# Moving the modulation products of layer 1 from the middle to the end of each up-projection slot

### What is the reference?

```python
def modulation(cond, w, b):
    return jnp.split(jax.nn.silu(cond) @ w + b, 6, axis=-1)      # w is 1024 x 6144

def conv_ffn(h, w_up, w_conv, w_down):
    u = dwconv(h @ w_up, w_conv)                                 # w_up is 1024 x 5632
    val, gate = jnp.split(u, 2, axis=-1)
    return (jax.nn.silu(gate) * val) @ w_down

def reference(...):
    for i in range(DEPTH):                                       # DEPTH = 2
        sh1, sc1, gt1, sh2, sc2, gt2 = [m[:, None, :] for m in modulation(c, mod_w[i], mod_b[i])]
        csh1, csc1, cgt1, csh2, csc2, cgt2 = modulation(c_ctx, mod_w[i], mod_b[i])
        ...
        x = x + gt2 * conv_ffn(modulate(rms_norm(x, norm_ffn_g[i]), sh2, sc2),
                               ffn_up[i], ffn_conv[i], ffn_down[i])
        ...
    return rms_norm(x, final_g)
```

### What was edited?

In `FfnUp.pe` the call of `mod_products` moves out of the loop over the two column blocks. Before, it stood after the 24 matmuls of block m = 0 of a slot and ahead of the 24 of block m = 1; after, it stands behind both. The number of products, their operands, the bank, the plan of loads, and the turn at slot 20 are the same.

```diff
--- before.py
+++ after.py
@@ -1341,10 +1341,11 @@
                 split_matmuls(pe, by_seg(self.bank(i)), [
                     (wh[:, kk, m * P:m * P + P], wl[:, kk, m * P:m * P + P], hT[:, :, kk, :], lT[:, :, kk, :]) for kk in range(KD)],
                     frees=k.w_used.sem if m == 0 else None).then_inc(self.mm_done.sem, 1)
-                if m == 0 and self.mods is not None and 2 <= s < 18:
+            if self.mods is not None:
+                if 2 <= s < 18:
                     mod_products(k, pe, self.mods + s - 2)
-            if self.mods is not None and s == 20:
-                mod_turn(k, pe, mod_batch(self.mods // 2))
+                if s == 20:
+                    mod_turn(k, pe, mod_batch(self.mods // 2))
 
     def act(self, act):
         k, acc = self.k, self.acc
```

### What does the profiler show before the change?

The page is one execution under the profiler, slowest core; times in us unless marked ns, Lnnn a source line. Parts: engine busy times, 40 slices in busy tenths (PEclk is TensorE's granted clock), DMA queues, the critical chain, the costliest instruction groups (busy, mean ns, idle before and its releaser), DMA issues. The chain is left out here.

```text
span 1565.3 us, 30140 instructions
## 1 busy us (share of the span) xinstructions
PE 1426.8 (91%) x13235; PEld 1174.8 (75%) x13235; DVE 890.8 (57%) x1279; ACT 591.3 (38%) x937; POOL 113.2 (7%) x113
## 2 busy tenths in 40 slices
PE   3798999799998598999999999799999998799998
PEld 2566677677897286777778888588887778799998
DVE  3548634445463537555555312779685765688854
ACT  3223544212221325333343212444553553455534
POOL 0000000233232000000000000000002330000000
PEclk8899989799999798999999999899999998899999
DMA  9221100143415031556663232222243003366652
GB/s 318 85 86 54 55 28 28 43 154 119 138 58 164 29 107 54 161 163 187 184 165 108 81 108 68 78 81 91 83 134 108 1 1 135 108 188 182 180 178 108
DMA packets 170764, 172.24 MB, mean 110 GB/s; under 512 B 15270, under 2 KB 135946, under 8 KB 170634
## 3 DMA queue, kind: packets, MB, share of 16 engines
q1 hardware_dynamic: 169328, 169.33, 35.4%
q10 hardware_dynamic: 1306, 0.99, 0.2%
HBM read 169.26 MB, written 1.05 MB: 109 GB/s over the span
## 5 line engine op out<-in xcount | busy, mean ns | idle before, releaser
L619 PE MATMUL bank<-h,w_hi 128*128 128x512 f32 (+2 forms) x1032 | 360.3, 349 | 13.1 <-DVE h L1259 7.6
L306 DVE TENSOR_TENSOR w_lo<-w_raw,w_hi 128x2048 fp32r<-128x2048 f32 (+1 forms) x99 | 225.3, 2276 | 246.6 <-ACT w_hi L296 246.4
L622 PE MATMUL bank<-h,w_hi 128*128 128x512 f32 (+2 forms) x1032 | 350.8, 340 | 0.0
L623 PE MATMUL bank<-h,w_lo 128*128 128x512 f32 (+2 forms) x1032 | 350.5, 340 | 0.0
L296 ACT ACTIVATE w_hi<-w_raw 128x2048 fp32r<-128x2048 f32 (+1 forms) x99 | 187.9, 1898 | 236.9 <-PE bank L619 185.2
L619 PEld LDWEIGHTS bank<-h,w_hi 128*128 128x128 f32 (+1 forms) x1032 | 197.9, 192 | 51.6 <-issue 31.4
L637 DVE SCALAR_TENSOR_TENSOR acc<-bank,params,acc 128x510 f32<-128x510 f32 (+3 forms) x272 | 173.5, 646 | 95.1 <-ACT acc L1371 70.1
L622 PEld LDWEIGHTS bank<-h,w_hi 128*128 128x128 f32 (+1 forms) x1032 | 198.0, 192 | 23.0 <-issue 2.9
L623 PEld LDWEIGHTS bank<-h,w_lo 128*128 128x128 f32 (+1 forms) x1032 | 197.6, 192 | 21.9
L1371 ACT ACTIVATE acc<-bank,params 128x512 f32<-128x512 f32 (+1 forms) x88 | 49.3, 582 | 167.4 <-PE bank L623 65.7
L619 PE MATMUL bank<-h_hi,w_hi_hyb 128*128 128x512 f32 (+1 forms) x184 | 78.4, 426 | 12.6 <-DVE h_lo L594 5.0
(11 more groups left out here) (377 smaller groups left out, 2589.9 us busy)
## 6 DMA issues: line engine op xcount, KB each, us to landing
w_raw<-in_ffn_up SPq DMA_DIRECT2D x88, 512.0 KB, 5.3
w_raw<-in_mod_w SPq DMA_DIRECT2D x40, 1024.0 KB, 5.3
w_raw<-in_ffn_down SPq DMA_DIRECT2D x22, 1024.0 KB, 4.9
w_raw<-in_ssm_w_in SPq DMA_DIRECT2D x20, 1024.0 KB, 5.2
w_raw<-in_hyb_w_in SPq DMA_DIRECT2D x9, 1024.0 KB, 5.1
mod_early<-in_mod_w SPq DMA_DIRECT2D x8, 1024.0 KB, 11.2
w_raw<-in_ssm_w_out SPq DMA_DIRECT2D x8, 1024.0 KB, 4.8
w_raw<-in_hyb_w_in SPq DMA_DIRECT2D x8, 256.0 KB, 5.2
```

What stands on the lines that cost most here:

```text
L306: dve.tensor_tensor(lo, raw, hi.bitcast(F32), ALU.subtract).then_inc(k.lo_done.sem, 1)
L619: mm = pe.matmul(out, wh, xh, start=(start and n == 0), stop=False)
L622: pe.matmul(out, wh, xl, start=False, stop=False)
L623: mm = pe.matmul(out, wl, xh, start=False, stop=(stop and n == last))
```

### How fast was the old version?

| | before |
|---|---|
| median of 3 runs | 1568.87 us (1567.11 to 1569.1) |
| profiled execution, own time | 1567.11 us |
| span in its trace | 1565.3 us |
| TensorE busy | 1426.8 us, 91% |
| VectorE busy | 890.8 us, 57% |
| ScalarE busy | 591.3 us, 38% |
| GpSimd busy | 113.2 us, 7% |
| HBM read | 169.26 MB, 109 GB/s over the span |

### What happened to the run time?

Change in run time: +0.97%.

| | before | after |
|---|---|---|
| median | 1568.98 us (1567.11 to 1571.31, 4 runs) | 1582.49 us (1579.77 to 1584.63, 4 runs) |
| span of the profiled execution | 1565.3 us | 1585.4 us |
| TensorE busy in it | 1426.8 us | 1436.4 us |
| HBM read | 169.26 MB | 169.26 MB |

The kernel became slower: the ratio is 1.0097, 95% interval 1.0076 to 1.0118. On 1568.9 us that is 15.2 us (11.9 to 18.5); the medians of the table lie 13.5 us apart. All 16 executions of the changed kernel that are on record have a median of 1584.2 us (1579.77 to 1589.46), 15.2 us above the kernel before. The profiled execution took 1587.52 us by itself, so its trace shows somewhat more than the median has.

The account below looks back on a forecast made before the run. TensorE was taken as the limit in layer 0's first up-projection; 16 slots with a wait in every second one gave 8 x 1.25 = 10 us on top of 1569 us, so 1579 us, range 1573 to 1584.

Parts of the forecast that it names:

- What sets the end: First up-projection of layer 0: TensorE sets the pace, busy 25.00 of 25.00 us at granted clock 1.00; waits can't be won back.
- The cause: Slots of layer 0's first up-projection: products end 5.5 us later, freeing their staging buffer later; next weights queue behind its load.
- The threshold: From products' end to first use of the weights: 17.6 us before, 4.2 us to spare; 12.1 us after the move.
- The pattern: Over the 16 slots: a wait in every second slot, 8 waits, as each wait delays the following products too.
- the size of a wait: TensorE at a slot's start: chain of 13.3 us against 12.1 us available, about 1.2 us, summed as 8 x 1.25 us.
- the chain: Products' end to weights ready: modulation load, weights queued behind it, hi split, lo split; about 13.4 us, later taken as 13.3.
- the landing time: Load queue, modulation load's issue to start of the hi split: 8.8 us from 630.01, 8.9 us from 690.52.
- the slots that were to be just in time: Slots between those that wait: after a wait delays the products, the chain from the slot between just fits, without a wait.
- The way to the other side: Load queue: weights issued right behind the modulation load land over 1.2 us sooner, time stays 1569 us; within 0.2% had chance 0.12.

### Why was the prediction right in its mechanism and too small in its size?

**What sets the end.** The prediction said that TensorE is the limit in this stretch, busy all the time at full clock, so that any wait put into it lengthens the kernel. This held. Of the 20.1 us by which the profiled spans differ (1585.4 and 1565.3), 17.3 lie between the first matmul of slot 1 and the first load of the down projection, 0.1 behind it, and the remaining 2.7 ahead of it, in stages that the change leaves alone.

**The cause.** It said that the products cost nothing new themselves, and that their later end frees the staging buffer later, behind which the ordered queue holds back the next weights. This is what happens, and it is the main cause of the measured loss of 13.5 us. With the products left at the slot's end and only the plan of loads changed, each modulation load one place pair later so that the weights queued behind it are needed a slot later, the kernel took 1567.6 us against 1567.89 before (ratio 1.0004, 0.9991 to 1.0016), with an instruction order on the four compute engines identical to that of the changed kernel. A cost of the products at the slot boundary itself would have stayed. The Trainium skill (DMA: Bandwidth & Descriptors, "Queues, rings and completion order") says that on each DMA engine "descriptors are consumed in ring order". The trace agrees as far as it goes: weights issued 0.47 us behind a modulation load of 1 MB are in use 8.6 to 9.9 us after that load's issue, and with half of those bytes left out ahead of them 7.4 to 8.6 us after.

**The threshold.** It said that 4.2 us of slack stood against a move of 5.5 us. With the products moved by only 2.7 us the kernel took 1569.65 us (ratio 1.0004, 0.9991 to 1.0017), TensorE busy for all of a window of 175 us within the slots; moved by the full 5.5 us it took 1582.49. So the slack lies between these two, which is where it was forecast.

**The pattern.** It said one wait in every second slot, eight in all. Largely so, but there were nine: slot lengths run 12.10, 13.20, 12.10, 13.15, 13.27, 12.25, 14.02 us and so on. The weights that the end of a slot's products releases are those of two slots on, so a round trip spans two slots and one wait serves both. That count belongs to this distance: moved 2.7 us further, into the next slot, the products close the loop over a single slot, every slot has a wait of 4.7 to 5.8 us, and the kernel took 1682.77 us.

**The step that failed: the size of a wait.** The sum was 8 waits of 1.25 us, 10 us in all, which gave 1579 us with a range of 1573 to 1584. The changed kernel took 1582.49 us in the median of 4 executions and 1584.2 in that of 16, just outside the range: 13.5 us more than before between the medians of 4, 15.2 (11.9 to 18.5) by the ratio. Measured in the trace, the term is nine waits of 1.5 us in the mean, 13.6 us, and behind two of them 3.3 us at the lower clock. (The sum was also loose in itself: it found the chain to be 13.4 us and went on with 13.3. With 13.4 it would have been 8 x 1.3 = 10.4 us.) Two things were missing from the term.

First, the landing time. The prediction took 8.8 to 8.9 us from issue to split out of two slots. Over the 15 slots of the kernel before, the distance is 8.7 to 10.1 us, 9.2 in the mean. A late one, from its trace:

```profile
666.32 0.37 SPq L281 DMA_DIRECT2D w_raw<-in_mod_w  x1
...
676.41 1.92 ACT L296 ACTIVATE w_hi<-w_raw 128x2048 fp32r<-128x2048 f32 x1 [3.77 <-DMA w_raw<-in_ffn_up]
```

There the slack hides the spread. With the mean in place of the two good slots the chain is 0.13 + 9.2 + 4.4 = 13.7 us, and the same sum gives 8 x 1.6 = 13 us, an estimate from these rows. Where there is no slack a late landing is paid: with half of each modulation load left out, 12 of 15 landings took 7.4 to 7.6 us and cost nothing, and the three of 8.2 to 8.6 us were followed by the only waits, 0.5 to 0.9 us. In the changed kernel the landing takes 8.6 to 9.9 us, mean 9.1, and the nine waits add up to 13.6 us, the longest 2.30, some of them in the slots that were to be just in time.

Second, the clock. The prediction had no term for it. Behind each of the two longest waits, 2.30 and 2.29 us, the matmuls start 0.43 us apart instead of 0.23 for about eight matmuls: the granted clock is 0.50 there, 1.2 GHz, where it had been 2.4. TensorE had been busy at full clock up to each of these waits. Each fall cost about 1.65 us, 3.3 in this execution. The 1.9 us wait in the slot of 14.02 us left the clock at 1.00. The Trainium skill (TensorE: Matmul & The Clock Gate, "What's actually happening") names the same two levels, 1.2 and 2.4 GHz. The trace agrees: the granted clock is 0.50 from 743.50 to 746.40 us and 1.00 from 747 to 752. Eight matmuls that start 0.43 instead of 0.23 us apart make 8 x 0.20 = 1.6 us, close to the 1.65 measured on the slot.

**The way to the other side.** It named that weights issued right behind the modulation load might land over 1.2 us sooner. They did not: with 0.47 us between the two issues the split starts 8.69 us after the first in one slot and 9.93 us in another; in the changed kernel issuing the weights 2.2 us behind that load, in place of 0.47, gave 8.66 us too. What did shorten the chain is fewer bytes: with half of each modulation load left out, so 1.5 MB in place of 2 in the queue, the waits shrank to 2.2 us and the kernel took 1573.23 us.

What stays open: what makes one landing 8.6 us and the next 9.9; some 3 of the 5.3 us that the kernel with half of each modulation load is above the one before, which lie in stages that its edit leaves alone; and how many falls of the clock an execution has, as there is a trace of only one of the changed kernel.

### What carries over to other kernels?

When work moves later on a saturated engine, follow what its end releases: find the next load that the freed buffer admits, everything that stands behind it in the same ordered queue, and the moment when that is first needed; compare the chain with the distance, with the spread of landing times and not a good one. If the chain no longer fits, the order of the loads can be mended as well as the place of the work: here moving each modulation load one place pair down the plan brought back all that was lost. And count over how many steps the loop closes: 2.7 us further on, where it closes over one slot in place of two, the loss was 115 us, and a sum that kept the waits in every second slot had given 31 to 47.

### What was not expected of the hardware?

Waits of 2.29 and 2.30 us, in a stretch in which TensorE had otherwise been busy at full clock, were followed by matmuls at the lower clock, 0.43 us apart in place of 0.23, while the waits of up to 1.9 us in the same trace were not, nor was one of 2.08 us in the kernel with the products in the next slot; each such fall took 1.65 us more. And the time from the issue of 1 MB to the use of another 1 MB queued behind it varies from slot to slot of one execution, 8.7 to 10.1 us in the kernel before and 8.6 to 9.9 in the changed one, with loads of the same size and order in every slot.
